# A two-layer decoder trunk: layer two's input by DMA transposes, x1 written back inside attention, and the recurrence's output products in two PSUM banks

### What is the reference?

```python
# D_MODEL 1024, BATCH 8, SEQ 2048, two layers; alpha = 4 ** 0.25
for layer in range(2):
    mod = einsum('bd,de->be', silu(c), ada_w[layer]) + ada_b[layer]
    shift, scale, gate = split(mod[:, None, :], 3, axis=-1)
    h = x * (1.0 + scale) + shift
    y = hgrn2_mixer(h, ...) if layer == 0 else swa_mixer(h, ...)
    x = layer_norm(alpha * x + (1.0 + gate) * y, ln_g[layer], ln_b[layer])

# hgrn2_mixer: q, fx, i, z = split(h @ w_in, 4); 16 heads of 128
#   f = lb + (1-lb)*sigmoid(fx); k = (1-lb)*sigmoid(-fx)
#   S_t = diag(f_t) S_{t-1} + k_t i_t^T;  o_t = S_t^T q_t     (chunkwise)
#   return (rms_norm(o) * norm_w * silu(z)) @ w_out
# swa_mixer: q (32 heads of 64), k, v (4 kv heads), z = split(h @ w_in)
#   attention over a window of 128 keys with ALiBi and a sink per head
#   return (attention * silu(z)) @ w_out
```

### What does the change do?

Four things change. (1) Between the output projection and `hT`, GpSimd multiplies the normalised tile by a row and adds a row (LayerNorm's gain and bias joined with layer two's scale and shift), with bf16 output, and two DMA transposes of 128x512 for each tile write `hT`; TensorE's transposes and ScalarE's evictions of them are gone. (2) The stored tile is now the normalised one before gain and bias; while attention runs, it is loaded again, VectorE applies gain and bias to the left half and GpSimd to the right half (two instructions each per tile, in attention steps 4 to 35), and it is stored back. (3) All eight late pieces of the modulation are made as columns (128x1 matmuls), and turned into rows by one transpose and a store and broadcast loads through DRAM. (4) The recurrence's output products go to banks 7 and 6 in turn.

```diff
+        def pool_h(tt):
+            pool.wait_ge(nrm_ok, tt + 1)
...
+            pool.tensor_tensor(tH, xin[0][tt % 4], lnp_g[0], ALU.mult).then_inc(ga_ok, 1)
+            pool.wait_ge(ga_ok, tt + 1)
+            if tt >= 2:
+                pool.wait_ge(h_in[tt % 2], 32 * (tt // 2))
+            for half in range(2):
+                hsl = slice(half * 512, half * 512 + 512)
+                pool.tensor_tensor(hb[tt % 2][:, hsl], tH[:, hsl], lnp_b[0][:, hsl], ALU.add).then_inc(hb_ok, 1)
...
+        def pool_x1(V):
+            if not 4 <= V < 36:
+                return
+            k, hsl = (V - 4) // 2, slice(512, 1024)
+            pool.wait_ge(pm1_ok, s_step(V, 1) + 1)
+            if V % 2 == 0:
+                pool.wait_ge(ld_n[k % 3], 16 * (k // 3 + 1))
...
+                pool.tensor_tensor(x1s[k % 3][:, hsl], x1s[k % 3][:, hsl], x1g[:, hsl], ALU.mult).then_inc(xg_ok, 1)
+            else:
+                pool.wait_ge(xg_ok, k + 1)
+                pool.tensor_tensor(x1s[k % 3][:, hsl], x1s[k % 3][:, hsl], x1b[:, hsl], ALU.add).then_inc(x1_ok, 1)
...
+        def dve_x1(V):          # the same on VectorE, left half; called first in each attention step
+                dve.tensor_tensor(x1s[k % 3][:, hsl], x1s[k % 3][:, hsl], x1g[:, hsl], ALU.mult).then_inc(xh_ok, 1)
+                dve.tensor_tensor(x1s[k % 3][:, hsl], x1s[k % 3][:, hsl], x1b[:, hsl], ALU.add).then_inc(xd_ok, 1)
...
@@ sp_program, loop over the 16 tiles
-                sp.wait_ge(y_ok, tt + 1)
+                sp.wait_ge(nrm_ok, tt + 1)
                 sp.dma_start(out=out_d[tt * 128:(tt + 1) * 128, :], in_=xin[0][tt % 4]).then_inc(st_x1[tt % 4], 16)
                 if tt >= 1 and tt + 3 < 16:
                     n = tt + 3
-                    sp.wait_ge(tp_ps, tt)
+                    sp.wait_ge(ga_ok, tt)
...
+                for half in range(2):
+                    sp.wait_ge(hb_ok, 2 * tt + half + 1)
+                    sp.dma_start(out=hT[:, half * 4:half * 4 + 4, tt * 128:(tt + 1) * 128], in_=hb[tt % 2][:, half * 512:half * 512 + 512],
+                                 transpose=True).then_inc(h_in[tt % 2], 16)
@@ sp_program, loop over the 64 attention steps
+                if 6 <= V < 38 and V % 2 == 0:
...
+                    sp.dma_start(out=out_d[k * 128:(k + 1) * 128, :], in_=x1s[k % 3]).then_inc(st_x1[k % 3], 16)
+                if 1 <= V < 33 and V % 2 == 1:
...
+                    sp.dma_start(out=x1s[k % 3], in_=out_d[k * 128:(k + 1) * 128, :]).then_inc(ld_n[k % 3], 16)
@@ pe_late_ada
-            w = ada1[j % 4]
-            if 2 <= j < 6:
-                mm = pe_mod(w, banks[7])
-            else:
-                for dc in range(8):
-                    mm = pe.matmul(banks[7], cbc[:, dc, :], w[:, dc, :], start=(dc == 0), stop=(dc == 7))
-            mm.then_inc(ada_ps, 1)
+            pe_mod(ada1[j % 4], banks[7]).then_inc(ada_ps, 1)
@@ pe_O
-            if U > 0:
-                pe.wait_ge(u_ok, U)
+            if U > 1:
+                pe.wait_ge(u_ok, U - 1)
+            if 8 <= U < 40 and U % 4 == 0:
+                pe.wait_ge(ada_ok, (U - 8) // 4 + 1)
...
+            ob = banks[7 - U % 2]
...
-                mm = pe.matmul(banks[6][:, csl], pT[U % 2][:, csl], v_tm[U % 6][:, c, :], start=True, stop=first)
+                mm = pe.matmul(ob[:, csl], pT[U % 2][:, csl], v_tm[U % 6][:, c, :], start=True, stop=first)
@@ pe_k (pe_v alike; pe_q1 loses its wait)
-            pe.wait_ge(h1_ok, 32 * (tb + 1))
+            pe_h(4 * tb + 2)
+            pe_h(4 * tb + 3)
@@ pe_program
             for tt in range(16):
                 pe_out(0, tt)
-                if 3 <= tt < 11:
-                    pe_tp(tt - 3)
-                if 10 <= tt < 15:
-                    pe_tp(tt - 2)
-
-            pe_tp(13)
-            for m in range(4):
-                pe_k(m, m % 2, m // 2)
-            pe_tp(14)
-            for m in range(4, 6):
+            for m in range(6):
                 pe_k(m, m % 2, m // 2)
             pe_v(6, 0)
-            pe_tp(15)
```

More of the change, by code:

```diff
@@ L36, in build_program @@
     adaw_d = din("ada_w", [12, 128, 4096])
-    adab_d = din("ada_b", [2, 3 * D])
-    adabT_d = din("ada_bT", [128, 32])
+    adabT_d = din("ada_bT", [128, 48])
+    lnT_d = din("ln_T", [128, 16])
     lng_d = din("ln_g", [2, D])
@@ L76, in build_program @@
         cactb = sb("cactb", [128, 8], BF16)
-        cbc = sb("cbc", [128, 8, 128], BF16)
-        adabT = sb("adabT", [128, 2, 2, 8])
+        hb0 = sb("hb0", [128, D], BF16)
+        adabT = sb("adabT", [128, 2, 3, 8])
+        lnT = sb("lnT", [128, 2, 8])
+        modv = sb("modv", [128, 4, 8])
+        modt = sb("modt", [128, 8])
         lbl = sb("lbl", [128, 16, 2])
@@ L87, in build_program @@
         g1p = [sb(f"g1p{L}", [128, D]) for L in range(2)]
-        modfm = [sb(f"modfm{L}", [128, 2, 8]) for L in range(2)]
+        modfm = [sb("modfm0", [128, 2, 8])]
         stC = sb("stC", [128, 2, 6])
@@ L137, in build_program @@
         lnp_b = [f32v(77, 1024), f32v(0, 1024)]
+        tH = f32v(93, 1024)
+        modr = hb0[0:32, 0:256].bitcast(F32)
+        hb = [hb0[:, :], smask[:, :].bitcast(BF16)]
+        x1s = [f32v(77, 1024), f32v(81, 1024), g1p[0][:, :]]
+        x1g, x1b = f32v(53, 1024), f32v(57, 1024)
         wkv = bf16v(53, 4096).rearrange("p (c n) -> p c n", n=512)
@@ L178, in build_program @@
             sem("lv_ok"), sem("rstd_ok"), sem("nmr_ok"), sem("nrm_ok"), sem("lg_ok"), sem("y_ok"))
-        tp_ps, h1_ok = sem("tp_ps"), sem("h1_ok")
+        mb_ok, mg_ok, mt_ps, mr_ok, st_mod = sem("mb_ok"), sem("mg_ok"), sem("mt_ps"), sem("mr_ok"), sem("st_mod")
+        ga_ok, hb_ok, h_in = sem("ga_ok"), sem("hb_ok"), [sem(f"h_in{i}") for i in range(2)]
+        ld_n, xg_ok, x1_ok = [sem(f"ld_n{i}") for i in range(3)], sem("xg_ok"), sem("x1_ok")
+        xh_ok, xd_ok = sem("xh_ok"), sem("xd_ok")
         kv_ps, kv_ok = sem("kv_ps"), sem("kv_ok")
@@ L369, in pool_lead_in @@
             pool_gd(2, 0)
[L371 to L375, removed]
-                if tt == 0:
[L377 to L386, removed]
+        def pool_h(tt):
+            pool.wait_ge(nrm_ok, tt + 1)
+            if tt == 0:
+                pool.wait_ge(ld_ln, 32)
+            if tt >= 1:
+                pool.wait_ge(hb_ok, 2 * tt)
+            pool.tensor_tensor(tH, xin[0][tt % 4], lnp_g[0], ALU.mult).then_inc(ga_ok, 1)
[5 more added lines that the diff above has]
+                pool.tensor_tensor(hb[tt % 2][:, hsl], tH[:, hsl], lnp_b[0][:, hsl], ALU.add).then_inc(hb_ok, 1)
@@ new lines, in pool_norm0, with pool_norm1 @@
+        def pool_norm0():
+            for tt in range(16):
+                pool_h(tt)
+                if 1 <= tt < 5:
+                    pool_w_sw4(wkv, ld_kv, 4, tt - 1)
+                if 5 <= tt < 9:
+                    pool_w_sw4(wq1[0], ld_q1[0], 0, tt - 5)
+                if 9 <= tt < 13:
+                    pool_w_sw4(wz1[0], ld_z1[0], 5, tt - 9)
+        def pool_norm1():
+            for tt in range(15):
+                xa = xin[1][tt % 4]
+                pool.wait_ge(nrm_ok, 17 + tt)
+                if tt == 0:
+                    pool.wait_ge(ld_ln, 96)
+                pool.tensor_tensor(xa, xa, lnp_g[1], ALU.mult).then_inc(lg_ok, 1)
+                pool.wait_ge(lg_ok, tt + 1)
+                pool.tensor_tensor(xa, xa, lnp_b[1], ALU.add).then_inc(y_ok, 1)
@@ L426, in pool_mixer1 @@
                     pool_w_sw4(wz1[1], ld_z1[1], 8, V - 33)
+                if 37 <= V <= 40:
+                    if V == 37:
+                        pool.wait_ge(kv_ps, 16)
+                        pool.wait_ge(x1_ok, 16)
+                        pool.wait_ge(xd_ok, 16)
+                    pool_wo1(0, V - 37)
+                if 41 <= V <= 44:
+                    if V == 41:
+                        pool.wait_ge(st_x1[0], 160)
+                        pool.wait_ge(st_x1[1], 144)
+                    pool_wo1(3, V - 41)
                 if 45 <= V <= 48:
@@ L434, in pool_mixer1 @@
                     pool_wo1(2, V - 49)
+                pool_x1(V)
         def pool_program():
@@ L454, in pool_program @@
                 pool_period(k)
-            pool_norm(0)
+            pool_norm0()
             pool_mixer1()
-            pool_norm(1)
+            pool_norm1()
         def sp_kT(U):
@@ L488, in sp_seam @@
                 sp.dma_start(out=ident_f[:], in_=ident_d).then_inc(ld_idf, 16)
-            if 2 <= U < 4:
-                L = U - 2
-                sp.dma_start(out=g1p[L][:], in_=adab_d[L:L + 1, 2 * D:3 * D].partition_broadcast(128)).then_inc(ld_gate, 16)
+                sp.dma_start(out=lnT[:], in_=lnT_d.rearrange("p (a m) -> p a m", a=2)).then_inc(ld_idf, 16)
+            if U == 48:
+                sp.wait_ge(mr_ok, 1)
+                sp.dma_start(out=out_d[2044:2048, :].rearrange("q (c p) -> (q c) p", p=128), in_=modr).then_inc(st_mod, 16)
+            if U == 52:
+                sp.wait_ge(st_mod, 16)
+                for L in range(2):
```

(109 more changed lines are left out.)

30 lines of the change are left out of this document (8 added, 22 removed).

### Where does the old version spend its time?

The page is one execution under the profiler, slowest core; times in us unless marked ns, Lnnn a source line. Parts: engine busy times, 40 slices in busy tenths (PEclk is TensorE's granted clock), DMA queues, the critical chain, the costliest instruction groups (busy, mean ns, idle before and its releaser), DMA issues.

```text
span 1171.2 us, 26784 instructions; the slowest of 8 cores (1165.8 to 1171.2 us)
## 1 busy us (share of the span) xinstructions
PE 1086.7 (93%) x7992; PEld 644.7 (55%) x7992; DVE 818.1 (70%) x1558; ACT 780.4 (67%) x1304; POOL 707.2 (60%) x624
## 2 busy tenths in 40 slices
PE   0377999999999999999989999999999999999995
PEld 0244666767666676776655555644444444444442
DVE  1146888888888888888856667256666666667777
ACT  2368888888888888888844675377676766652221
POOL 2038878888888788887837687023332323226876
PEclk9988999999999999999999999999999999999998
DMA  9966987778785883433466664036764625523543
GB/s 173 236 111 85 136 101 96 96 97 98 96 101 75 95 100 66 74 61 59 62 111 186 179 160 146 19 44 85 91 86 60 81 37 69 82 69 119 167 155 126
DMA packets 140877, 119.74 MB, mean 102 GB/s; under 512 B 109120, under 2 KB 109504, under 8 KB 139712
## 3 DMA queue, kind: packets, MB, share of 16 engines
q0 software_dynamic: 25056, 55.68, 34.7%
q1 hardware_dynamic: 115680, 62.34, 24.7%
HBM read 123.33 MB, written 16.78 MB: 120 GB/s over the span
## 4 chain that ended last, share of the span: by engine, by line
PE 69%; DMA 8%; DVE 7%; ACT 6%; issue 5%; POOL 3%; DVEq 0%; SPq 0%; ACTq 0%; POOLq 0%
PE pair L641 10%; PE bank L887 10%; PE pair L784 9%; PE bank L844 9%; PE pair L612 9%; PE pair L625 8%; ACT L1059 3%; DMA sb_oT<-ada_w 3%; DVE sb_arena L1312 3%; PE pair L903 3%; PE pair L916 3%; DMA sb_arena<-x 2%; PE bank L684 2%; POOL sb_arena L378 1%; DMA sb_arena<-sb_arena 1%
## 5 line engine op out<-in xcount | busy, mean ns | idle before, releaser
L641 PE MATMUL pair<-sb_arena,sb_hT 128*128 128x256 bf16 x2048 | 236.5, 274 | 2.1 <-ACT sb_arena L1044 2.1
L641 PEld LDWEIGHTS pair<-sb_arena,sb_hT 128*128 128x128 bf16 x2048 | 199.8, 98 | 33.1 <-issue 4.2
L393 POOL TENSOR_TENSOR sb_arena<-sb_arena,sb_den 128x512 f32<-128x512 f32 x64 | 66.3, 1036 | 232.8 <-DVE sb_den L1456 232.8
L784 PE MATMUL pair<-sb_arena,sb_oT 128*128 128x512 bf16 x904 | 197.4, 379 | 0.0
L784 PEld LDWEIGHTS pair<-sb_arena,sb_oT 128*128 128x128 bf16 x904 | 88.4, 98 | 103.7
L1245 DVE TENSOR_TENSOR_SCAN sb_arena<-sb_smask,sb_arena 128x512 f32<-128x512 f32 x64 | 124.9, 1951 | 28.2 <-DMA sb_smask<-smask 11.1
L612 PE MATMUL pair<-sb_hT,sb_arena 128*128 128x512 bf16 x512 | 125.0, 388 | 10.2 <-DVE sb_hT L1227 6.5
L1434 DVE TENSOR_TENSOR sb_arena<-sb_arena 128x1024 bf16<-128x1024 bf16 x124 | 91.3, 736 | 59.8 <-ACT sb_arena L1173 59.8
L1173 ACT ACTIVATE sb_arena<-pair 128x1024 bf16<-128x1024 f32 x124 | 120.4, 1021 | 11.4 <-PE pair L903 11.4
L625 PE MATMUL pair<-sb_hT,sb_arena 128*128 128x512 bf16 x512 | 123.1, 384 | 4.8 <-DVE sb_arena L1255 4.8
L210 POOL TENSOR_TENSOR sb_arena<-sb_arena 128x512 f32<-128x512 f32 x64 | 67.1, 1048 | 100.1 <-DVE sb_arena L1245 100.1
(11 more groups left out here) (127 smaller groups left out, 1972.0 us busy)
## 6 DMA issues: line engine op xcount, KB each, us to landing
out<-sb_arena SPq DMA_DIRECT2D x31, 512.0 KB, 3.2
sb_arena<-sw_w_in POOLq DMA_DIRECT2D x36, 256.0 KB, 5.3
sb_arena<-hg_w_vz POOLq DMA_DIRECT2D x32, 256.0 KB, 4.1
sb_oT<-ada_w POOLq DMA_DIRECT2D x32, 256.0 KB, 5.5
sb_arena<-x SPq DMA_DIRECT2D x16, 512.0 KB, 6.8
sb_arena<-out SPq DMA_DIRECT2D x16, 512.0 KB, 4.4
sb_oT<-xT POOLq DMA_DIRECT2D x3, 2048.0 KB, 23.4
sb_oT<-ada_w POOLq DMA_DIRECT2D x4, 1024.0 KB, 23.2
```

What stands on the lines that cost most here:

```text
L641: mm = pe.matmul(pair23[:, t * 256:(t + 1) * 256], hT[:, dc, (4 * i + t) * 128:(4 * i + t + 1) * 128], wVZ[h % 2][:, dc, :], start=(dc == ...
L784: mm = pe.matmul(banks[(tt % 2) * 2 + nb], oT[:, e, tt * 128:(tt + 1) * 128], w[:, nb * 512:(nb + 1) * 512], start=(e == 0), stop=(e == 15))
```

### What were the times without the change?

| what | before |
|---|---|
| time, median of 3 (lowest to highest), us | 1170.35 (1170.01 to 1172.55) |
| the profiled execution's own time / its span, us | 1172.29 / 1171.2 |
| TensorE busy, share of the span | 1086.7 us, 93% |
| TensorE weight load | 644.7 us, 55% |
| VectorE | 818.1 us, 70% |
| ScalarE | 780.4 us, 67% |
| GpSimd | 707.2 us, 60% |
| moved by DMA | 119.74 MB, mean 102 GB/s |
| granted TensorE clock, mean of each core | 0.987 to 0.990 |
| the chain that ended last, by engine | PE 69%, DMA 8%, DVE 7%, ACT 6%, issue 5%, POOL 3% |

### Did it help?

Change in run time: +3.7%.

The changed kernel takes 1214.12 us (median of 8, 1211.87 to 1219.84), against 1171.35 us before (median of 8): a ratio of 1.0369, 95% interval 1.0349 to 1.0389. It is slower by about 43 us, where 1150.5 us was forecast. The profiled execution took 1215.0 us, with a span of 1213.8 us.

What follows compares the result with a forecast made beforehand. TensorE was taken to bound the kernel wherever the change acts. From 1170.35 us, 21.7 us leave the path and 2 us are given back, about 1150.5 us, with a range of 1143 to 1160 us.

Steps and rivals of the forecast that it cites:

- what is added lies on engines with room: In attention: VectorE, busy 66% of a step of about 4.6 us, and GpSimd, at 33%, can take the added work.
- the least certain part: In attention: reloading and storing x1 adds 16.8 MB over about 147 us, some 114 GB/s above the 76 GB/s there.
- VectorE's share in attention: One more VectorE instruction of about 0.67 us per attention step brings its busy share from 66% to some 80%.
- given back: 2 us added back for some late transposes, stretched VectorE instructions and output tiles leaving only 6.91 us to each norm.
- The terms that leave the path: Three savings on TensorE's path, 13.9, 3.8 and 4 us, together 21.7 us.
- TensorE's transposes of layer two's input: Between output tiles of the output projection: eight transposes per tile leave, 0.87 us each time, 13.9 us for 16 tiles.
- the modulation made as columns: In the late pieces: making all as columns, instead of four as broadcast products taking 7.6 us, saves 3.8 us.
- the output products in two banks: In the recurrence: the 6.8 us wait for VectorE to read bank 6 should go; counted as 4 us, other inputs being late.
- The strongest way to a slower kernel: In attention: traffic and engine sharing delay masks or transposes, 1.2 us per 32 loaded steps, 38 us, about 1189 us; slower: 0.05.

### Why was the prediction wrong?

The prediction forecast 1150.5 us, 20 us faster; the kernel became 43 us slower, 1214.12 against 1171.35 us.

**Main cause: a load in VectorE's fixed order, issued too late.** The changed kernel loads the 16 tiles of x1, layer one's result, again during attention, and VectorE's first instruction on each tile stands ahead of attention's own masks. The load of a tile is issued only behind a transpose that VectorE itself releases in its turn just before, so almost nothing of an attention step of about 4.6 us is left for the landing: where the chain of waits was followed, a load was issued at 801.90 us, VectorE was free for it at 802.72 us, and it landed at 808.09 us. Three loads in a row there took 4.9, 6.2 and 3.8 us to land. The store that frees a buffer held up one of the loads, by 1.7 us.

VectorE waited 66.5 us in 16 waits, 11.0 us of them for the first tile, whose load stood behind those of the gain and bias rows. TensorE behind it waited 45.3 us at the product of probabilities and v, and attention grew from 283.9 to 349.2 us. Of these 65.3 us, 46.3 us are more idle time of TensorE; the other 19.0 us are longer busy time, at a mean granted clock of 0.94 instead of 1.00: after a wait of 4.14 us eight products took 3.31 us instead of 1.89 us. With the loads and stores issued one step earlier, and the rows of gain and bias ahead of attention, nothing else changed, the kernel took 1166.49 us, 0.5% faster than before: 48 of the 64 us between forecast and result are gone with these moves. How they share the 48 us was not separated.

**The step that failed.** The prediction said that "what is added lies on engines with room", and weighed busy shares and bytes; for a load that is waited for, its sum had nothing. It took the traffic to be the least certain part. It never asked when the load is issued and when it is wanted, though the diff shows both: the load of tile k in step 2k+1 behind the transpose, VectorE's wait at the head of step 2k+4. Shares of busy time cannot show this. In the slow stretches VectorE was busy 17.9 of 30 us on average, less than the 19.3 us before.

**Traffic: no cost.** With all loads and stores of x1 in their places but the arithmetic left out, the kernel took 1152.98 us (one execution) and attention 283.6 us, at 183 and 165 GB/s in two stretches of 30 us.

**VectorE's share in attention: mis-sized.** The prediction added one instruction of 0.67 us per step and came to 80% busy. With early loads VectorE was busy 22.8 to 28.5 of 30 us, in the first full stretch 27.4 us or 91%. The instructions that were there already grew: beside GpSimd's work on x1 the multiplication of the probabilities by the mask took 1245 ns, against 731 ns with no arithmetic on x1 and 801 ns with GpSimd's half alone left out. The arithmetic of both halves together made attention 12 us longer, by the medians of the eight cores (295.2 against 283.6 us); the prediction had it at nothing but a part of its 2 us "given back". GpSimd's half is 5 us of this by the same medians (290.1 us without it), and 9 us by the times of the kernels (1166.49 against 1157.68 us, the latter one execution). The Trainium skill, page "SBUF — State Buffer", section "Who interferes with whom", says that a VectorE instruction with two SBUF inputs contends with a GpSimd instruction that reads SBUF, and that one with at most one SBUF input, outside the 2-port modes, does not. The traces agree: the mask's multiplication has two such inputs, and a multiplication on VectorE with one input in SBUF and one in PSUM stayed at 675 to 676 ns in all three kernels.

**The terms that leave the path: right in their sum, in part by luck.** The prediction took 21.7 us off the path and gave back 2 us (from 1170.35 us that makes 1150.65, put at 1150.5 us). The kernel that only loads and stores x1 ended 19.3 us earlier in its profile (1151.9 against 1171.2 us). Leaving out TensorE's transposes of layer two's input: forecast 13.9 us, measured 13.1 us from the first output tile to the first k projection and 1.1 us up to the first scores. The recurrence's pipeline with the modulation made as columns and the output products in two banks: forecast 3.8 and 4 us, 7.8 us together, measured 4.5 us there (3.2 us in the changed kernel). The banks are worth more than the 4 us forecast: putting the products back into one bank cost 8 us by the ratios, 6.3 us in the pipeline's stretch. And with one bank the columns brought no time: the pipeline took 533.6 us, against 530.5 us before, and TensorE waited 12.3 us there for VectorE to read the bank instead of 6.8 us. That its saved 3.8 us turned into this waiting is likely but not shown; other shifts in that order were not separated. One term was too small and the other too large, and they made up for a part of each other.

**The slower side.** The strongest way to a slower kernel was put at 1.2 us per step, 1189 us, by traffic and the engines' sharing. Traffic cost nothing, and the arithmetic on both engines about 12 us once the loads were early; the loop through the load was not among the rivals, and the 5% given to a slower end were far too few.

### What carries over to other kernels?

When work is moved into a stage with "room", follow every load of it from the instruction that lets it be issued to the one that wants it, in turns of the engine that waits: if the same engine stands at both ends less than one landing apart, it blocks its own successors, whatever its busy share. Issue the load of side work a turn earlier; putting its wait behind the main work of the turn should do as well, but was not tried here. Look at the store that frees the buffer too: here it held up a load only once. For VectorE and GpSimd side by side, take the durations of instructions with two SBUF inputs from a stretch where both run.

### What did the runs show of the hardware that was not expected?

With GpSimd at work on x1 in float32 instructions of 128x512, VectorE's 128x1024 bf16 multiplications took 1245 ns instead of 731 ns, and GpSimd's own multiplications of 128x512 in attention 1328 ns instead of 1036 ns. Doubling the DMA traffic, to 183 and 165 GB/s with transposes among it, left VectorE's and TensorE's durations alone: the mask's multiplication took 731 ns against 734 ns before, and a product of probabilities and v 193 ns in both.
